# Applying a layer norm's mean and an adaLN shift through one-row matmuls

**Profiler page.** How to read it: one execution, slowest core, us unless ns; L and a number is a source line. 1 busy time by engine, 2 the same in 40 slices (tenths; PEclk the granted TensorE clock), 3 DMA queues, 4 the chain that set the end, 5 groups by cost and what they waited for, 6 DMA issues and landing times.

```text
span 3712.5 us, 47660 instructions; the slowest of 8 cores (3684.9 to 3712.5 us)
## 1 busy us (share of the span) xinstructions
PE 2447.9 (66%) x14200; PEld 1308.0 (35%) x14200; DVE 1455.2 (39%) x3079; ACT 1847.6 (50%) x3044; POOL 136.5 (4%) x232
## 2 busy tenths in 40 slices
PE   1344442754588787885949726546979878869595
PEld 1112211432244343444627313222434434345272
DVE  0566663754311212116546347533121121264562
ACT  0455553312587887874232232125868878742422
POOL 0000000000000000001102000000000000011020
PEclk9766665886699898997979868767988989979797
DMA  8423324000100000003737440001000000046373
GB/s 144 112 88 99 97 63 104 1 6 1 39 1 1 17 1 17 1 1 49 107 67 100 85 118 1 6 0 39 1 17 1 1 16 1 1 66 108 64 109 76
DMA packets 73960, 169.41 MB, mean 46 GB/s; under 512 B 5104, under 2 KB 18672, under 8 KB 72688
## 3 DMA queue, kind: packets, MB, share of 16 engines
q0 software_dynamic: 34512, 96.22, 16.2%
q1 hardware_dynamic: 39200, 70.15, 6.1%
HBM read 254.16 MB, written 8.39 MB: 71 GB/s over the span
## 4 chain that ended last, share of the span: by engine, by line
PE 54%; DVE 23%; ACT 8%; DMA 7%; issue 6%; DVEq 1%; ACTq 0%; POOL 0%; SPq 0%; POOLq 0%
PE ps L565 14%; PE ps L548 12%; PE ps L655 8%; DVE arena L268 5%; DVE arena L266 4%; PE ps L676 3%; PE ps L701 3%; DVE arena L303 3%; PE ps L248 3%; ACT arena L559 3%; PE ps L250 2%; PE ps L486 2%; DMA arena<-w_down_p 2%; DMA arena<-w_ada_p 2%; DVE arena L478 2%
## 5 line engine op out<-in xcount | busy, mean ns | idle before, releaser
L559 ACT ACTIVATE arena<-ps 128x704 bf16<-128x704 f32 x1536 | 1011.1, 853 | 32.7 <-PE ps L548 26.1
L565 PE MATMUL ps<-arena 128*128 128x352 bf16 x3072 | 730.3, 319 | 66.7 <-ACT arena L559 65.9
L548 PE MATMUL ps<-arena 128*128 128x352 bf16 x3072 | 736.6, 323 | 24.5 <-DVE arena L275 14.0
L248 PE MATMUL ps<-arena 128*128 128x512 bf16 (+2 forms) x344 | 157.5, 459 | 358.1 <-DVE arena L245 237.7
L270 ACT ACTIVATE arena<-arena 128x512 bf16<-128x512 f32 (+4 forms) x344 | 250.2, 727 | 272.8 <-DVE arena L268 266.3
L548 PEld LDWEIGHTS ps<-arena 128*128 128x128 bf16 x3072 | 302.3, 99 | 219.9 <-issue 45.6
L655 PE MATMUL ps<-arena 128*128 128x257 bf16 x2816 | 346.0, 277 | 43.2 <-ACT arena L270 43.2
L565 PEld LDWEIGHTS ps<-arena 128*128 128x128 bf16 x3072 | 210.9, 98 | 422.2 <-issue 398.4
L655 PEld LDWEIGHTS ps<-arena 128*128 128x128 bf16 x2816 | 277.3, 99 | 120.7 <-issue 44.8
L246 ACT ACTIVATE arena<-arena 128x512 bf16<-128x512 f32 (+2 forms) x344 | 171.8, 537 | 234.0 <-DMA arena<-xT_all 106.2
L569 DVE RECIPROCAL arena<-ps 64x352 f32<-64x352 f32 x24 | 56.7, 2361 | 547.4 <-PE ps L565 547.4
(11 more groups left out here) (90 smaller groups left out, 2424.4 us busy)
## 6 DMA issues: line engine op xcount, KB each, us to landing
arena<-w_up_p POOLq DMA_DIRECT2D x176, 256.0 KB, 4.5
arena<-xT_all SPq DMA_DIRECT2D x16, 2048.0 KB, 11.3
arena<-w_down_p POOLq DMA_DIRECT2D x32, 704.0 KB, 7.6
arena<-xT_own SPq DMA_DIRECT2D x12, 1408.0 KB, 11.7
arena<-w_ada_p POOLq DMA_DIRECT2D x6, 2048.0 KB, 22.5
arena<-ropek SPq DMA_DIRECT2D x32, 256.0 KB, 3.0
arena<-w_in_p POOLq DMA_DIRECT2D x2, 4096.0 KB, 32.7
outT<-arena SPq DMA_DIRECT2D x32, 256.0 KB, 2.5
```

What stands on the lines that cost most here:

```text
L248: op("tensor", lambda e, i=i, k=k: e.matmul(ps[:, bm, :T], lhsT=ones, rhs=xb[i][:, :T], start=(k == 0), stop=(k == n - 1)), reads=[f"xb{i} ...
L548: op("tensor", lambda e, j=j, hd=hd, kt=kt, bank=bank: e.matmul(ps[:, bank, :CW], lhsT=kT[:, kt * 128:(kt + 1) * 128], rhs=qTp[:, 2 * j + ...
L559: op("scalar", lambda e, sb=sb, b0=b0: e.activation(out=pT[sb][:, :, :], in_=ps[:, b0:b0 + 2, :CW], func=AF.Exp, scale=0.125), reads=[pk(b ...
L565: op("tensor", lambda e, hd=hd, kt=kt, sb=sb, i2=i2: e.matmul(ps[:, hd, :CW], lhsT=Vx[:, kt, hd * 64:hd * 64 + 128], rhs=pT[sb][:, i2, :], ...
```

**Old kernel.**

| | before |
|---|---|
| median time | 3719.25 us |
| profiled execution: time / span of the slowest core | 3714.3 / 3712.5 us |
| PE matmul, DVE, ACT busy over the span | 2447.9, 1455.2, 1847.6 us |
| 111 to 566 us (keys and values): PE, DVE, ACT busy; granted clock | 200.30, 299.97, 237.38 of 455 us; 0.68 |
| 566 to 630 us (tail of that, loads of the first half): PE, DVE, ACT busy | 13.48, 17.42, 13.01 of 64 us |
| 630 to 745 us (first half's own projection): PE, DVE, ACT busy; granted clock | 78.20, 85.98, 42.47 of 115 us; 0.83 |

**Reference program.**

```python
def adaln_modulate(x, shift, scale):
    mu = jnp.mean(xf, axis=-1, keepdims=True)
    var = jnp.mean(jnp.square(xf - mu), axis=-1, keepdims=True)
    y = ((xf - mu) * lax.rsqrt(var + EPS)).astype(x.dtype)
    return y * (1.0 + scale) + shift
...
        u = adaln_modulate(x, shift1, scale1)
        proj = u @ w_in[l]
        q, k, v, glu = jnp.split(proj, split_cols, axis=-1)
```

**Patch.** For the key/value and own projections the input is no longer written as ((x - mean) * rstd) * (1 + scale) + shift, but only as x * (1 + scale) * rstd, in one VectorE operation per tile. What is missing is added in the projection's accumulation: a one-row matmul of minus the column sums of (1 + scale) times W with the row mean * rstd, and another of the column sums of shift times W with a row of ones. The column sums are made by `fold_rows` on TensorE once for the key/value weights and once in each half for the own weights. The other layer norms keep `ln_apply`.

```diff
+        def ln_apply_fold(srcs, dsts, T, mrb):
+            for k, ((ap, key), (dap, dkey)) in enumerate(zip(srcs, dsts)):
+                op("vector", lambda e, ap=ap, dap=dap, k=k: e.scalar_tensor_tensor(
+                    out=dap, in0=ap, scalar=mcol(M_SC1P + k), in1=s_rstd[:, :T], op0=ALU.mult, op1=ALU.mult),
+                   reads=[key, "mod", "s_rstd"], writes=[dkey])
+            op("vector", lambda e, mrb=mrb: e.tensor_tensor(out=mr_row[mrb][0:1, :T], in0=s_mean[0:1, :T], in1=s_rstd[0:1, :T], op=ALU.mult),
+               reads=["s_mean", "s_rstd"], writes=[f"mr{mrb}"])
+
+        def fold_rows(W, wkey, N, ncs_row, sb_row, rkey, bank):
+            for n0 in range(0, N, 512):
+                w = min(512, N - n0)
+                for (col, row, sgn) in ((sc_bf, ncs_row, -1.0), (sh_bf, sb_row, 1.0)):
+                    for kc in range(8):
+                        op("tensor", lambda e, col=col, kc=kc, n0=n0, w=w: e.matmul(
+                            ps[0:1, bank, :w], lhsT=col[:, kc:kc + 1], rhs=W[:, kc, n0:n0 + w], start=(kc == 0), stop=(kc == 7)),
+                           reads=[wkey, "scsh"], writes=[pk(bank)])
+                    op("scalar", lambda e, row=row, n0=n0, w=w, sgn=sgn: e.activation(
+                        out=row[0:1, n0:n0 + w], in_=ps[0:1, bank, :w], func=AF.Identity, scale=sgn),
+                       reads=[pk(bank)], writes=[rkey])
+
+        def fold_mm(bank, T, ncs_row, sb_row, rkey, c0, mrb):
+            op("tensor", lambda e: e.matmul(ps[:, bank, :T], lhsT=ncs_row[0:1, c0:c0 + 128], rhs=mr_row[mrb][0:1, :T], start=False, stop=False),
+               reads=[rkey, f"mr{mrb}"], writes=[pk(bank)])
+            op("tensor", lambda e: e.matmul(ps[:, bank, :T], lhsT=sb_row[0:1, c0:c0 + 128], rhs=ones_row[0:1, :T], start=False, stop=True),
+               reads=[rkey, "ones_row"], writes=[pk(bank)])
...
         P.dma("gpsimd", sl_wkv, [(Wkv, w_in_d[:, :, 2048:2432])], writes=["Wkv"])
+        ncs_k = AR.alloc([384], BF16)
+        sb_k = AR.alloc([384], BF16)
+        fold_rows(Wkv, "Wkv", 384, ncs_k, sb_k, "rows_k", 6)
         def kv_A(ck):
...
             ln_stats(srcs, 512, ones1024, "ones1024", 0, 1)
-            ln_apply(srcs, [(uT[b][:, k, :], f"uT{b}") for k in range(8)], 512,
-                     [mcol(M_SC1P + k) for k in range(8)], [mcol(M_SH1 + k) for k in range(8)], ["mod"])
+            ln_apply_fold(srcs, [(uT[b][:, k, :], f"uT{b}") for k in range(8)], 512, b)
...
-                        ps[:, bank, :], lhsT=Wkv[:, kc, c0:c0 + 128], rhs=uT[b][:, kc, :], start=(kc == 0), stop=(kc == 7)),
+                        ps[:, bank, :], lhsT=Wkv[:, kc, c0:c0 + 128], rhs=uT[b][:, kc, :], start=(kc == 0), stop=False),
                        reads=["Wkv", f"uT{b}"], writes=[pk(bank)])
+                fold_mm(bank, 512, ncs_k, sb_k, "rows_k", c0, b)
...
+                op("tensor", lambda e, s4=s4, b=b: e.matmul(
+                    ps[:, 4, s4 * 128:(s4 + 1) * 128], lhsT=mr_row[b][0:1, s4 * 128:(s4 + 1) * 128], rhs=ncs_k[0:1, 256:384], start=False, stop=False),
+                   reads=["rows_k", f"mr{b}"], writes=[pk(4)])
+                op("tensor", lambda e, s4=s4: e.matmul(
+                    ps[:, 4, s4 * 128:(s4 + 1) * 128], lhsT=ones_row[0:1, 0:128], rhs=sb_k[0:1, 256:384], start=False, stop=True),
+                   reads=["rows_k", "ones_row"], writes=[pk(4)])
...
             P.dma("gpsimd", sl_wown, [(Wown, w_in_d[:, :, 0:2048])], writes=["Wown"])
+            ncs_o = tAB_bf[:, 0:2048]
+            sb_o = tAB_bf[:, 2048:4096]
+            fold_rows(Wown, "Wown", 2048, ncs_o, sb_o, "rows_o", 7)
...
                 ln_stats(srcs, CW, ones1024, "ones1024", 0, 1)
-                ln_apply(srcs, [(uo[b][:, k, :], f"uo{b}") for k in range(8)], CW,
-                         [mcol(M_SC1P + k) for k in range(8)], [mcol(M_SH1 + k) for k in range(8)], ["mod"])
+                ln_apply_fold(srcs, [(uo[b][:, k, :], f"uo{b}") for k in range(8)], CW, b)
...
+                        fold_mm(bank, CW, ncs_o, sb_o, "rows_o", c0, b)
```

More of the change, by code:

```diff
@@ L190, in build_program @@
     outT_v = outT.rearrange("(kc p) t -> p kc t", p=128)
-    NA = 50176
+    NA = 51200
     with contextlib.ExitStack() as st:
@@ L218, in build_program @@
         s_rstd = AR.alloc([512], F32)
-        tA = [AR.alloc([512], F32) for _ in range(2)]
-        tB = [AR.alloc([512], F32) for _ in range(2)]
+        tAB = AR.alloc([2048], F32)
+        tA = [tAB[:, i * 512:(i + 1) * 512] for i in range(2)]
+        tB = [tAB[:, (2 + i) * 512:(3 + i) * 512] for i in range(2)]
+        tAB_bf = tAB.bitcast(BF16)
         r_sq = AR.alloc([512], F32)
@@ L225, in build_program @@
         r_t2 = AR.alloc([512], F32)
+        sc_bf = AR.alloc([8], BF16)
+        sh_bf = AR.alloc([8], BF16)
+        ones_row = AR.alloc([512], BF16)
+        mr_row = [AR.alloc([512], BF16) for _ in range(2)]
         base_top = AR.top
@@ L327, in build_program @@
            reads=["mod"], writes=["mod"])
+        op("vector", lambda e: e.tensor_copy(out=sc_bf, in_=mod[:, M_SC1P:M_SC1P + 8]), reads=["mod"], writes=["scsh"])
+        op("vector", lambda e: e.tensor_copy(out=sh_bf, in_=mod[:, M_SH1:M_SH1 + 8]), reads=["mod"], writes=["scsh"])
+        op("vector", lambda e: e.memset(ones_row, 1.0), writes=["ones_row"])
         P.barrier()
@@ L365, in kv_B @@
                         ps[:, 4, s4 * 128:(s4 + 1) * 128], lhsT=uT[b][:, kc, s4 * 128:(s4 + 1) * 128], rhs=Wkv[:, kc, 256:384],
-                        start=(kc == 0), stop=(kc == 7)),
+                        start=(kc == 0), stop=False),
                        reads=["Wkv", f"uT{b}"], writes=[pk(4)])
+                op("tensor", lambda e, s4=s4, b=b: e.matmul(
[4 more added lines that the diff above has]
+                   reads=["rows_k", "ones_row"], writes=[pk(4)])
             psv = ps[:, 4, :].rearrange("p (a b) -> p a b", a=4)
@@ L436, in own_B @@
                             op("tensor", lambda e, bank=bank, c0=c0, kc=kc, b=b: e.matmul(
-                                ps[:, bank, :CW], lhsT=Wown[:, kc, c0:c0 + 128], rhs=uo[b][:, kc, :], start=(kc == 0), stop=(kc == 7)),
+                                ps[:, bank, :CW], lhsT=Wown[:, kc, c0:c0 + 128], rhs=uo[b][:, kc, :], start=(kc == 0), stop=False),
                                reads=["Wown", f"uo{b}"], writes=[pk(bank)])
+                        fold_mm(bank, CW, ncs_o, sb_o, "rows_o", c0, b)
                     rope_rms(bq, bq + 1, 6, V_QG, rqC[:, cs], rqS[:, cs], ["rq"],
```

**Forecast.** The prediction took VectorE and the waits behind it, not TensorE, to pace the key/value stage. Its terms, -125 + 13 + 56 - 28 + 10 = -74 us, gave 3640 us, range 3595 to 3685.

**Effect.** The edit saved 1.9% of the run time.

The changed kernel takes 3644.64 us (median of ten runs, lowest 3641.33) against 3724.83 us for the kernel before on the same chips (ten runs, lowest 3708.53). The ratio is 0.9805, 95% interval 0.9787 to 0.9823: about 2% faster.

A forecast was written before the change was run, and what follows sets the result against it.

The forecast's parts named there:

- The strip of sixteen passes becomes eight, and ScalarE's tail goes: Key/value chunk: sixteen VectorE passes over 10.9 us become eight, about 6 us with a row product; 7 us behind shrink to 4.
- A period of about 21 us, 8.3 us less: Key/value stage: time from one chunk to the next falls from 29.5 to some 21 us; 15 times 8.3, 125 us off.
- Plus 13 us at the start, for weights and row sums: Key/value start: row sums queued before the statistics make the first chunk wait for its weights and 16 matmuls, plus 13 us.
- Plus 28 us in each half for the row sums of the own weights, and per half 14 back from the normalising less 5 for the one-row matmuls: Own stage: row sums after the 4 MB load add 28 us twice; normalising returns 14 a half; fold matmuls cost 10 altogether.
- The added one-row matmuls hide under VectorE: Key/value chunk: ten added one-row matmuls, about 1.4 us on TensorE, cost nothing because VectorE sets the pace.
- The clock might rise sooner in the statistics; little counted: Statistics: shorter TensorE idle could let them start at full clock, worth up to 2 us a chunk; little of it counted.
- The way to slower: New VectorE operation costs as much as the two replaced, leaving only the tail's gain: near 3755 us; slower given 0.04.

**Why the prediction was right, and where it was off.**

The forecast was 3640 us, from a sum that took 74 us off 3719, and the measured time was 3644.64 us, in a ratio of 0.9805. The main cause is the one forecast: in the key/value stage VectorE, with the ScalarE work that trails it, sets the pace of a chunk, and the fold took the mean period of the 16 chunks from 29.0 to 21.6 us. With the fold in that stage alone the stage took 389.8 us where the kernel before took 489.8, and the kernel 3618.1 to 3622.5 us.

That the number came so close is in part luck. The key/value stage gained 101.5 us, where the forecast had 125 less 13 for its start; the own stage lost 36 us, where it had 38. The other stretches nearly cancel, and the median core's span fell by 65 us. The slowest core's fell by 71.5, because it lay 10 us above the median core before and 3 us after, which nothing in the forecast had in view.

Point by point:

- *The strip of sixteen passes becomes eight, and ScalarE's tail goes.* Right, and both count. With two passes kept and only ScalarE's scaling gone the period was 25.6 us; with one pass and ScalarE's scaling kept it was 23.9 us; with both it was 21.7. So the passes are worth 3.9 to 5.1 us, and the tail 2.2 to 3.4.
- *A period of about 21 us, 8.3 us less.* Somewhat too good: 7.4 us. The forecast's own pieces, a strip of 10.9 us that becomes about 6 and the 7 us behind it that become about 4, add up to 7.9 and not 8.3. In the chunk shown after, the strip with its small product took 7.3 us and what is behind it 3.2. The step that failed is the price of the new operation, taken as issued every 0.66 us from a neighbouring operation (in the trace before it starts at 420.76 us and the next one at 421.42). Each of the eight waited for the completion of the one before it, since all eight counted as writers of one buffer, and they started every 0.86 us. With the eight tiles named apart the strip fell from 6.74 to 5.39 us, the period to 20.5 us and the kernel to a ratio of 0.9733. The forecast's price was that of an operation without a wait; the code had one.
- *Plus 13 us at the start, for weights and row sums.* Right in size: from the issue of the weights' load the first statistics ended 11.8 us later, 42.6 us in place of 30.8 in the median of the cores.
- *Plus 28 us in each half for the row sums of the own weights, and per half 14 back from the normalising less 5 for the one-row matmuls.* Close. Without the row sums the two own stretches were 25.0 and 22.4 us shorter; against the old normalising, with the fold's one-row matmuls still in, they were 8.7 us shorter each (174.9 and 175.2 us against 183.6 and 183.9). The own stage lost 19.9 and 16.2 us against the kernel before, and 16.3 and 13.7 against the one with the fold in the key/value stage alone.
- *The added one-row matmuls hide under VectorE.* Right in the key/value stage, where VectorE has no idle time between its strip and the rope (by the code there are twelve in a chunk, the forecast counted ten). In the own stage only the net is measured, the 8.7 us won with them in; what they cost by themselves there is not shown.
- *The clock might rise sooner in the statistics; little counted.* The granted clock over the key/value stage did rise, from 0.68 to 0.82, and it bought nothing in the statistics: from the first cast to the end of their matmuls they took 6.2 us a chunk on the mean, before and after, because they still begin at the low clock. In the chunk shown the granted clock was 0.50 (1.2 GHz) from 422.70 to 425.20 us and 1.00 (2.4 GHz) from 425.50 to 427.30. What the clock did change is the rope's matmul, 2.04 us at 0.50 behind 11.66 us of idle before and 1.10 us at 1.00 behind 1.11 us of idle after; so about 0.9 us of the old tail was the low clock. Two statistics matmuls of one shape in a chunk of the kernel after, in its timeline (start, us taken, idle before), the first behind 6.35 us of idle:

```profile
422.71 0.63 PE L256 MATMUL ps<-arena 128*128 128x512 bf16 x1 [6.35 <-DVE arena L251]
...
425.76 0.38 PE L256 MATMUL ps<-arena 128*128 128x512 bf16 x1
```

The way to slower, that the new operation would cost as much as the two it replaces, did not come about: one operation is 0.75 us, against 0.69 for each of the two that it replaces.

What is not explained: the first half's convolution came out 3.5 us longer in the median of the cores, with no change in its code, and also 2.4 us longer with the fold in the key/value stage alone. Three of the eight cores of the kernel before took 227.0 to 228.5 us there against 224.8 to 224.9 on the others, so the change need not be its cause.

**What to carry to other kernels.**

Price an algebraic fold at both ends: where its removed passes lie on the chain, and where its added preparation is queued. An in-order engine puts a preparation that needs a late load in front of everything behind it, and here that turned a gain of 5 to 6 us a half in the own stage into a loss of 16 to 20, against the 101 won elsewhere. And price an operation by the distance between starts in a place with the same waits, not by its own duration: one buffer name for eight disjoint tiles cost a fifth of the strip.

**What the runs showed of the hardware.**

Eight VectorE operations of 0.75 us each took 5.39 us when none waited for another, so each started 0.66 us after the last, before it had ended; with a wait on completion between them they took 6.74 us. The Trainium skill, page VectorE: DVE Perf Modes, says in the section The DRAIN you can't avoid, of eight copies, that a semaphore after each operation costs nothing extra beside none. For the operation here (two f32 tensors and a column scalar, 128x512) the wait cost 0.2 us each and 0.7% of the kernel's time (0.9805 against 0.9733), so the measurement decides against it. The same section adds that a next operation that is not held (kept back until every earlier one has finished) starts earlier, and the trace agrees: without the wait each started 0.09 us before the last had ended.
